# Four reorderings in a fused hybrid-mixer block: the last masks, softmax maxima, S5 loads and latent sums

### Which function is being tuned?

```python
# SSD scan, per chunk of 128 tokens (32 heads of 64, 4 groups)
y_diag = jnp.einsum('bclsgk,bcsgkp->bclgkp', decay * cb[..., None], xdt)
y_off  = jnp.einsum('bclgn,bcgkpn->bclgkp', cm, prev) * jnp.exp(a_cs)[..., None]
y = (y_diag + y_off + xs * ssd_d) * jax.nn.silu(z)

# attention to the memory, 4 heads of 256
scores = jnp.einsum('bshd,bmhd->bhsm', q, k) * (MEM_HEAD_DIM ** -0.5)
probs = jax.nn.softmax(scores, axis=-1)
y_mem = jnp.einsum('bhsm,bmhd->bshd', probs, v)

# S5 layer: diagonal complex state space, 64 groups of 16 channels, 64 states
_, _, s_re, s_im = lax.associative_scan(_ssm_combine, (a_re, a_im, bu_re, bu_im), axis=1)
y = (jnp.einsum('blgp,ghp->blgh', s_re, c_re) - jnp.einsum('blgp,ghp->blgh', s_im, c_im))

# MLA layer
c_q, c_kv, k_rope, z = jnp.split(h @ w_in, [768, 1024, 1056], axis=-1)
q = rmsnorm(c_q, q_norm) @ w_uq
kv = rmsnorm(c_kv, kv_norm) @ w_ukv
```

### Which lines change?

Four places change. In the SSD stage the masks of the very last tile come after the addition of the tile before, as everywhere else in the loop. In the memory attention the maxima of heads 0 and 1 are taken at the start, and those of head h + 2 at the end of the turn of head h, instead of those of head h + 1 within it. In the S5 stage GpSimd clears the two buffers of output matrices at the start and loads them right behind the store of the kernels, ahead of the kernels' own loads. In MLA TensorE does the cross-partition sums of both latent norms at the end of the entry stage, ahead of the key GEMM, instead of behind that GEMM.

```diff
@@ stage_ssd, VectorE
                 for j in range(4):
-                    last = (g, j) == (G - 1, 3)
-                    if last:
-                        mask_decays(4 * g + j)
                     if j > 0:
                         add_y(g, j - 1)
-                    if not last:
-                        mask_decays(4 * g + j)
+                    mask_decays(4 * g + j)
                     if j > 0:
                         gate_y(g, j - 1)
@@ stage_entry, TensorE
                 if i in side.tensor:
                     side.tensor[i](pe)
+            for x in {id(x): x for x, _ in stats}.values():
+                x.sum_total(pe)
@@ stage_mem_attention, VectorE
-            row_max(0, 0)
-            row_max(0, 2)
+            for h in range(2):
+                row_max(h, 0)
+                row_max(h, 2)
             for h in range(H):
                 for t in range(TC):
...
-                if h + 1 < H:
-                    row_max(h + 1, 0)
                 u = sc[h][2]
                 C.full(dve, u)
                 dve.tensor_copy(L.PT[:, 0, :], C.bank[u.b][:]).then_inc(C.bank_read[u.b], 1)
-                if h + 1 < H:
-                    row_max(h + 1, 2)
                 if h > 0:
                     low(h - 1)
+                if h + 2 < H:
+                    row_max(h + 2, 0)
+                    row_max(h + 2, 2)
             low(H - 1)
@@ stage_s5_u, GpSimd
             C.full(pool, before)
+            for n in range(2):
+                pool.memset(L.CA[n][:], 0.0).then_inc(zeroed.sem, 1)
             pool.wait_ge(made.sem, made.at(KD + 1))
             pool.dma_start(C.io["s5_conv"][:, :, 112:].rearrange("b p x -> p b x"), L.K[:]).then_inc(kept.sem, 16)
+            pool.wait_ge(zeroed.sem, zeroed.at(1))
+            for b in range(2):
+                loads.load_outputs(pool, b)
             pool.wait_ge(kept.sem, kept.base + 16)
             for b in range(2):
                 loads.load_kernels(pool, b)
-            pool.wait_ge(entry.summed.sem, entry.summed.at(KD))
-            for n in range(2):
-                pool.memset(L.CA[n][:], 0.0).then_inc(zeroed.sem, 1)
-            pool.wait_ge(zeroed.sem, zeroed.at(1))
-            for b in range(2):
-                loads.load_outputs(pool, b)
@@ stage_mla_latents, TensorE
             C.gemm(pe, kr, C.H.tiles(KD), seen)
-            qn.sum_total(pe)
-            kvn.sum_total(pe)
             for i, t in enumerate(tiles):
```

### What does the profiler show before the change?

The page is one execution under the profiler, slowest core; times in us unless marked ns, Lnnn a source line. Parts: engine busy times, 40 slices in busy tenths (PEclk is TensorE's granted clock), DMA queues, the critical chain, the costliest instruction groups (busy, mean ns, idle before and its releaser), DMA issues.

```text
span 1906.0 us, 26095 instructions
## 1 busy us (share of the span) xinstructions
PE 1860.0 (98%) x10128; PEld 1510.4 (79%) x10128; DVE 1249.5 (66%) x1925; ACT 904.5 (47%) x1563; POOL 472.8 (25%) x506
## 2 busy tenths in 40 slices
PE   7999999999999999999999999999999999999998
PEld 5787877888667888968899787888787866688877
DVE  7998785647559336555467855778668467649364
ACT  5546877311288214442243254547545555545332
POOL 0492110574358504024123621020001200000000
PEclk9999999999999999999999999999999999999999
DMA  4236542335222535525626934521133411124221
GB/s 169 86 102 195 164 145 80 113 122 185 96 81 89 166 111 166 200 79 174 198 83 181 225 99 109 125 76 56 56 101 110 137 45 34 34 89 142 91 77 67
DMA packets 70875, 222.16 MB, mean 117 GB/s; under 512 B 17105, under 2 KB 17793, under 8 KB 69729
## 3 DMA queue, kind: packets, MB, share of 16 engines
q1 hardware_dynamic: 43056, 157.83, 25.0%
q0 software_dynamic: 24240, 55.79, 10.4%
q10 hardware_dynamic: 3456, 6.87, 1.3%
HBM read 203.23 MB, written 14.81 MB: 114 GB/s over the span
## 4 chain that ended last, share of the span: by engine, by line
PE 85%; DVE 9%; ACT 3%; issue 2%; DMA 1%; DVEq 0%; POOL 0%; SPq 0%; ACTq 0%
PE bank L489 24%; PE bank L491 23%; PE bank L490 23%; DVE ring_low L451 2%; PE bank L3697 1%; PE bank L2151 1%; PE bank L3730 1%; PE bank L1075 1%; PE bank L2158 1%; PE bank L2351 1%; PE bank L2324 1%; DVE lru_x L2252 1%; ACT ring_high L446 1%; DVE sq L706 1%; PE bank L3469 1%
## 5 line engine op out<-in xcount | busy, mean ns | idle before, releaser
L451 DVE TENSOR_TENSOR ring_low<-ring,ring_high 128x1024 fp32r<-128x1024 f32 x283 | 391.1, 1393 | 261.4 <-ACT ring_high L446 260.9
L446 ACT ACTIVATE ring_high<-ring 128x1024 fp32r<-128x1024 f32 x283 | 297.2, 1056 | 520.1 <-PE bank L491 519.6
L489 PE MATMUL bank<-h_high,ring_high 128*128 128x512 f32 (+1 forms) x1276 | 503.9, 395 | 19.6 <-DVE ring_low L826 11.5
L491 PE MATMUL bank<-h_high,ring_low 128*128 128x512 f32 (+1 forms) x1276 | 491.2, 385 | 0.0
L490 PE MATMUL bank<-h_low,ring_high 128*128 128x512 f32 (+1 forms) x1276 | 491.1, 385 | 0.0
L489 PEld LDWEIGHTS bank<-h_high,ring_high 128*128 128x128 f32 x1276 | 241.0, 189 | 83.0 <-issue 30.7
L490 PEld LDWEIGHTS bank<-h_low,ring_high 128*128 128x128 f32 x1276 | 241.1, 189 | 48.5 <-issue 3.1
L491 PEld LDWEIGHTS bank<-h_high,ring_low 128*128 128x128 f32 x1276 | 240.8, 189 | 48.3
L489 PE MATMUL bank<-gated_high,ring_high 128*128 128x512 f32 (+1 forms) x240 | 85.4, 356 | 1.5 <-DVE gated_low L3299 1.1
L491 PE MATMUL bank<-gated_high,ring_low 128*128 128x512 f32 (+1 forms) x240 | 83.3, 347 | 0.0
L490 PE MATMUL bank<-gated_low,ring_high 128*128 128x512 f32 (+1 forms) x240 | 83.3, 347 | 0.0
(11 more groups left out here) (570 smaller groups left out, 3732.3 us busy)
## 6 DMA issues: line engine op xcount, KB each, us to landing
ring<-slabs SPq DMA_DIRECT2D x289, 512.0 KB, 3.3
acs_rows<-acs_rows POOLq DMA_DIRECT2D x16, 512.0 KB, 4.4
s_outputs<-s_ca POOLq DMA_DIRECT2D x4, 1152.0 KB, 5.3
x<-xT SPq DMA_DIRECT2D x2, 2048.0 KB, 8.8
exp_acs<-acs_rows POOLq DMA_DIRECT2D x16, 256.0 KB, 10.0
s_b<-s_br POOLq DMA_DIRECT2D x8, 512.0 KB, 4.3
s_rows<-s_powers POOLq DMA_DIRECT2D x16, 256.0 KB, 7.0
s_inputs<-s_w POOLq DMA_DIRECT2D x8, 512.0 KB, 3.6
```

What stands on the lines that cost most here:

```text
L446: act.activation(self.ring_high[:, self.splits_before[s] % AHEAD, :], self.ring[:, s % RING, :], ACT.Copy)\
L451: dve.tensor_tensor(self.ring_low[:, s % RING, :], self.ring[:, s % RING, :], self.ring_high[:, self.splits_before[s] % AHEAD, :].bitcast( ...
L489: pe.matmul(out, w[0], x[0], start=start, stop=False, **flags)
L491: return pe.matmul(out, w[1], x[0], start=False, stop=stop, **flags)
```

### How long did it take before?

| | |
|---|---|
| median of 3 runs (lowest to highest) | 1907.74 us (1904.75 to 1907.91) |
| profiled execution's own time, and its span | 1907.74 us, 1906.0 us |
| granted TensorE clock, mean | 0.998 |
| busy: TensorE, VectorE, ScalarE, GpSimd | 1860.0 (98%), 1249.5 (66%), 904.5 (47%), 472.8 (25%) us |
| chain that ended last, by engine | TensorE 85%, VectorE 9%, ScalarE 3% |
| longest wait of TensorE, in a stage that isn't touched | 11.5 us, for `ring_low` of L826 |
| memory attention: TensorE's waits for `probs_t` | 1.5 us, 2 times |
| memory attention: the four normalisations of head 0 on VectorE | 811.79 to 813.94 us |
| S5: TensorE's wait for a load of the output matrices | 1.0 us, once, at 1112 us |
| MLA: TensorE's wait for `root` of L1455 | 0.7 us, once |

### What did the forecast say?

The prediction took TensorE, busy 98% of the span at full clock, to bound the kernel. Its terms, 2.1 + 2.0 + 2.1 = 6.2 us, added to 1907.74 us gave 1913.9 us, range 1909.5 to 1917.

### What happened to the run time?

Run time went up by 0.64%.

The changed kernel took 1917.77 us (median of 4 runs, 1916.16 to 1921.04) against 1907.12 us (4 runs, 1904.75 to 1907.91): ratio 1.0064, 95% interval 1.0045 to 1.0084. That is some 12 us slower: the two medians lie 10.7 us apart, and with its two further executions, of 1919.23 and 1922.38 us, the changed kernel has a mean of 1919.1 us, against 1906.7 us. The profiled execution of it took 1919.23 us, with a span of 1917.5 us and a mean granted clock of 0.996.

The account below looks back on a forecast made before the run.

Parts of the forecast that it names:

- TensorE bounds the kernel, and each new wait in its stream is added to the end: Whole kernel: TensorE is busy 98% of the span, so the change can win little and new TensorE waits lengthen it.
- SSD masks: State-space scan, last tile: masks now follow the addition, ending near 303.8 us; TensorE waits about 2.1 us.
- Maxima of head 1 ahead of the normalisation of head 0: Memory attention: the last transposes end near 816.3 us, where head 2's scores started at 814.28: about 2.0 us lost.
- Latent sums ahead of the key GEMM: MLA: TensorE idles until the gathering ends; near 2.8 us lost, 0.69 us root wait returned: 2.1 us.
- S5 clears and loads: S5: they come some 50 us earlier, but the only wait for such a load is at 1112 us: 0.
- At full clock: Whole kernel: TensorE was taken as busy 98% of the span at full clock; no term for a lower clock.
- The rival: Later stretches absorb the delays and waits of 1.5, 1.0, 0.7 us vanish: about 1904.8 us; faster by over 0.2%: 0.05.

### Why the direction was right and the size half of what came

The prediction was 1913.9 us (range 1909.5 to 1917.0); the kernel took 1917.77 us. It forecast 6.2 us of loss (2.1 for the masks, 2.0 for the maxima, 2.1 for the latent sums, nothing for S5 or the clock), and the ratio of 1.0064 is some 12 us.

1. **"TensorE bounds the kernel, and each new wait in its stream is added to the end": right.** With the late masks alone, TensorE waited 1.94 us at 302 us and the delay of 2.0 us was still there 1350 us later. Every wait that the four parts added could be found again in the starts of the matmuls behind it.

2. **SSD masks, forecast 2.1 us: right.** TensorE waited 1.95 us for the masks; the forecast's own figures, 303.8 less 301.84, give 1.96 and not 2.1. Alone, the part took 1907.13 us against 1905.88 us (ratio 1.0007, 0.9997 to 1.0016).

3. **Maxima of head 1 ahead of the normalisation of head 0, forecast 2.0 us: right.** TensorE waited 1.53 us and its matmuls were 1.9 us late behind the transposes. Alone, the part took 1907.70 us against 1905.86 us (ratio 1.0007, 0.9998 to 1.0017). In the profiled execution of the whole change half clock cost 1.7 us more here.

4. **Latent sums ahead of the key GEMM, forecast 2.1 us: the waits were right, the part was not.** The waits came to 0.56 + 1.86 us, less the 0.69 us that was returned: 1.7 us, and 1.9 us in the starts of the matmuls. But alone the part took 1912.28 us against 1905.88 us, the largest of the four. Its trace has TensorE at half clock for 6.8 us from the last 1.4 us of the wait on, over the second sum and part of the GEMM, and for 3.4 us more at 1544.5 us.

5. **S5 clears and loads, forecast 0: wrong, and the first step that failed.** I asked only whether someone waits for what was moved, and not what the moved clears would now run beside. They moved from 1019 us, where the one VectorE operation beside them took its usual 1.23 us, to 976 us, onto the VectorE chain that TensorE waits for at the entry of S5. VectorE's scaling of x (a `tensor_scalar`, SBUF to SBUF) then took 2.65 us instead of 0.48 us, and TensorE waited 1.97 us. The profile names nobody for that wait; that it comes from the clears is shown by moving them. With this part alone the kernel took 1909.39 us against 1905.86 us (ratio 1.0017, 1.0008 to 1.0027). With the whole change, but the clears behind the store of the kernels, the scaling took 0.48 us again and the ratio fell from 1.0064 to 1.0047; the loads, still early there, cost nothing visible. (The forecast had clears and output loads some 50 us earlier: that held for the clears, while with this part alone the first output loads went only from 1022.63 to 1007.85 us. And TensorE has a longer wait in S5 than the 1.0 us at 1112 us, 1.41 us for `u_tok`, which the change left as it was.) The Trainium skill, "SBUF — State Buffer", section "Who interferes with whom", has the rule: GpSimd shares VectorE's second port pair, `tensor_scalar` can take that pair, and "the other **fully blocks**". The trace agrees: the scaling ended at 979.75 us, just behind the second clear (979.46 us), while the `tensor_tensor` on the gathered squares that began at 976.49 us, inside the clears, took its usual 0.68 us.

6. **"At full clock": wrong, and the second step that failed.** The sum priced each wait as idle time only. In the profiled execution of the whole change three of the four new waits came with 3.4 us at 0.50 of the clock, for 1.7 us more in the memory attention, 1.5 us at the S5 entry and about 1.5 us in MLA; one such stretch of the kernel before, at its 1658 us, was gone (1.7 us back). Over all executions the mean clock of the changed kernel was 0.9955 (6 of them), that of the kernel before 0.9978 (19). An estimate from these: 0.0045 x 1917 us x 2 = 17 us at half clock against 0.0022 x 1906 us x 2 = 8 us, and each of these 9 us more costs at most half of itself, about 4 us.

7. **Which wait brings the half clock: above all that of the MLA sums.** The mean clock was 0.9978 with the late masks alone, 0.9977 with the maxima alone and 0.9975 with the S5 part alone (10 executions each), about as in the kernel before (0.9977 and 0.9978), but 0.9958 with the early sums alone (6). By the same estimate that is 16 against 9 us at half clock, at most 3.5 us of cost, nearly the 4 us of the whole change. The traces agree: with the early sums in, half clock came around their wait in all four profiled executions, for 3.4, 6.8, 3.4 and 6.8 us; at the wait of the memory attention in one of four, at that of the S5 entry in one of three, at that of the SSD masks in none of four. So the stretches in the memory attention and at the S5 entry are partly the luck of the profiled execution.

8. **The rival, that the kernel gets faster because old waits of 1.5, 1.0 and 0.7 us go away:** these would give 1904.5 us, where the forecast wrote 1904.8. It did not come: only the 0.7 us wait went away.

**Main cause of the outcome:** new idle time in TensorE's in-order stream. In the profiled pair the matmuls slipped by 2.0 (SSD), 1.9 (memory attention), 2.0 (S5 entry), 0.7 (S5 scan and small ones) and 1.9 us (MLA) at full clock, and by some 3 us net for half clock: 11.5 us, the difference of the spans. Of what the forecast left out, about 2 us are the S5 clears, and about 4 us the half clock, most of it at the MLA sums. Each of the four parts alone gave its share (0.07, 0.07, 0.17 and 0.33%, each known to about 0.1%), and they add up to the measured 0.64%. What stays open is why a given wait comes with half clock in one execution and not in another, and why that of the MLA sums always did: the 1.80 us wait at the end of MLA, which no part touches, had it in one of the eight profiled executions, that of the kernel before.

### What carries over to other kernels?

- When the diff moves an instruction that nobody waits for, look at what it will run beside. A GpSimd clear beside VectorE's `tensor_scalar` on a chain that TensorE waits for made 3.55 us of harmless work into 2 us of loss, and moving it 35 us later took that away.
- In a kernel that TensorE bounds, a new wait of 1.5 to 2 us cost its own length each time here, and in some executions 1.5 to 1.7 us more for half clock behind it; two waits close together (0.6 and 1.9 us, the MLA sums) came with half clock each time, and that part cost 6.4 us, of which the waits were 1.9. Price a wait as a range and not as its length.
- One profile does not tell what half clock costs on average: by the estimate above it overstated two places here and understated the third. The mean granted clock over all executions of each part showed it.
- A part worth 0.1% shows only in the trace: following the starts of the same matmuls in both traces gave each part its number, where the intervals of two of the timed parts still included no change.

### What did the runs show of the hardware that I had not expected?

- **A GpSimd `memset` and a VectorE `tensor_scalar` exclude each other, both ways.** Beside the clears the scaling took 2.65 us instead of 0.48 us; with four clears in a row, four scalings took 0.91, 2.10, 1.45 and 1.47 us, and the clears themselves went from 1.81 to as much as 2.07 us. Two clears that did not wait for each other (975.91 and 977.66 us) held off a scaling recorded from 977.10 us until both were through; where each clear waited for the one before, a scaling got in between.
- **Waits as short as 1.5 to 2.0 us can be followed by half clock.** In the profiles of this case the level was always 0.50 or 1.00. The Trainium skill, "TensorE: Matmul & The Clock Gate", Part 1, has these as its two states, 1.2 and 2.4 GHz; the traces agree.
- **It varies with the execution.** Mean clocks of the same kernel before ran from 1.000 (1904.43 us, its fastest execution) to 0.995 (1909.93 us, its slowest). The spread of 5.5 us between executions of one kernel goes along with the clock; no run here separates it from other causes.
